# Cross-attention's value products: probabilities stationary in tiles of 32 rows, divided by the sums afterwards, then turned

## The chip, the cores and the metric

One Trainium2 chip, all 8 cores, one launch. The metric is device time in microseconds of the slowest core. Everything is float32; the big weight products are done as three passes over parts that TensorE takes at full rate (a rounded high part and the rest), the attention products as plain float32.

## The reference, cut to what matters

Two layers. Each is a feed-forward block, a token-mixing block, cross-attention into 256 memory tokens with 4 heads of 256, and a second feed-forward block. The change is in the cross-attention alone:

```python
def cross_attend(h, k, v, wq, wo):
    q = (h @ wq).reshape(bsz, L, N_XHEADS, XHEAD_DIM)
    s = einsum('blhd,bmhd->bhlm', q, k) * (XHEAD_DIM ** -0.5)
    pr = softmax(s, axis=-1)
    o = einsum('bhlm,bmhd->blhd', pr, v).reshape(bsz, L, D_MODEL)
    return o @ wo
```

Keys and values of the prompt rows come from `rmsnorm(mem) @ w_kv` (computed on each core, 256 tokens), those of the sample rows from a cache in memory.

## The kernel before, in words

Each core holds R = 112 rows of activations: 94 prompt rows (64 own and 30 of halo), 2 rows of padding, and from row DEC0 = 96 on 16 rows of its own sample stream. All weights pass through every core as 188 units of 1 MB (`UNITS`). SP loads them into a ring of 7 slots `raw` (line 408), and loads unit i into its slot when DVE has finished unit i - 7 (line 407). ACT makes the rounded part `w_hi` of a unit (line 485, or 480 for the `kv` units, which are scaled by the norm's gain), DVE the rest `w_lo` (line 674 or 679), and PE multiplies in `three_passes` (lines 833, 836, 844), 12 matmuls of 512 columns for a unit, 24 for a `kv` unit.

The order of the work is one list, `PLAN`, that all engines walk through; each does what a step asks of it. ACT's and DVE's splits of the weights are put into that walk ahead of the step with the index `HI_BEFORE[unit]` or `LO_BEFORE[unit]`, which are worked out from `PLAN`: unit u is split when the walk has come to the first step that uses unit u - 3 (ACT) or u - 2 (DVE). Each engine is strictly in order, so what it waits for holds back all that comes after.

PSUM is shared out by steps: two banks for groups of 512 columns (`group_bank`, in turn), two for transposes and other turned results (`turn_bank`, in turn), two for the residual's sums, two for `kv`.

Cross-attention of a layer runs like this before the change. `q` is made by rows, copied by ACT into `qp`, turned by PE (`turn_q`, line 852) and scaled by DVE into `q_t` (line 783). POOL issues the load of the cached keys (line 454) earlier, and that of the cached values (line 456, 1 MB into `rows_in`) when the first `turn_q` is done. `score` (line 992) is one half of the heads, 2 of 4: the rows of `q_t` are stationary in tiles of 32 (`TILE`; three tiles against the prompt's keys, one against the cache's), the keys move, 256 columns at a time, and the result lies by rows in a group bank. DVE takes the maxima (line 789), ACT exponentiates into `qp` with the sums beside (line 614), DVE takes reciprocals (792) and scales `qp` (795). `turn_p` transposes the probabilities (line 852), DVE copies them into `p_t` (line 800). `o` (line 1005) has the values stationary, 128 x 128, and moves the turned probabilities, 96 columns against the prompt's values and 16 against the cached ones; its result is turned already, in a turn bank. ACT copies it into `y_hi` (618), DVE makes `y_lo` (line 679), and `proj` multiplies by `xattn_wo`, its four units 58 to 61 in layer 0 and 151 to 154 in layer 1. A `proj` unit is two steps of 6 matmuls; the first half of the columns goes over y's first half (`proj b 0 0`), then its second (`proj b 0 1`).

Between these steps four steps of the `kv` product fill PE, `fill[0]` to `fill[3]`, 12 matmuls each. In layer 0, `fill[1]` ends the values of heads 2 and 3, and `fill[2]` and `fill[3]` are of the next layer; in layer 1, `fill[2]` and `fill[3]` are the second part of the values of heads 2 and 3 (memory tokens 0 to 127, then 128 to 255), each followed by ACT's copy into `kv` (line 573).

The order before, with the weights' splits that fall in it (layer 0):

```
score 0, score 1, fill[1], turn_p 0, | ACT split 60, DVE split 59 | fill[2] first step,
turn_p 1, fill[3], o 0, o 1, | ACT split 61, DVE split 60 | proj 0 0, | ACT 62, DVE 61 | proj 0 1, ...
```

In layer 1 the numbers are 93 higher.

The functions that the diff touches, with the profile's line numbers:

Of the kernel before, what the change touches and what calls it, by code (L numbers as in the profile page):

```python
# [19 lines left out]
P = 128  # L20
# [104 lines left out]
def plan():  # L125
# [9 lines left out]
    for l in range(DEPTH):  # L135
# [36 lines left out]
        yield "turn_p", l, 0  # L172
        yield from fill[2]
        yield "turn_p", l, 1
        yield from fill[3]
        yield "o", l, 0
        yield "o", l, 1
        yield from proj_steps(b + 2, 0, 0)
# [15 lines left out]
GROUPS_512 = [s[:3] for s in PLAN if s[0] in ("in", "z", "q") and s[3] == 0 or s[0] == "score"]  # L194
GROUP_OF = {s: i for i, s in enumerate(GROUPS_512)}
IN_TURN = ("turn_x", "turn_h", "turn_k", "turn_b", "turn_q", "turn_p", "pool", "pool_w", "conv", "o")
# [4 lines left out]
def ends_on_act(step):  # L201

    return step[0] in ("turn_k", "q") or step[0] == "z" and step[2] != 1
# [41 lines left out]
def program(nc, d):  # L245
# [4 lines left out]
    with ctx:  # L250
# [108 lines left out]
        def turn_value(*key):  # L359
            return TURN_OF[key] + 1  # L360
# [56 lines left out]
        def _(pool):  # L417
# [10 lines left out]
            for l in range(DEPTH):  # L428
# [31 lines left out]
                pool.wait_ge(turned, turn_value("o", l, 1))  # L460
# [5 lines left out]
        def _(act):  # L466
# [47 lines left out]
            for place, step in enumerate(PLAN):  # L514
# [6 lines left out]
                if step in TURN_OF and kind in ("turn_x", "turn_h", "turn_k", "pool_w", "conv", "o"):  # L521
                    t = TURN_OF[step]
                    act.wait_ge(turned, t + 1)
                    out = chunks(turn_bank(t))
# [83 lines left out]
                elif kind == "score":  # L608
# [3 lines left out]
                    for c in range(2):  # L612
                        e = 2 * half + c
                        act.activation(qp[0:R, e * HD:(e + 1) * HD], group_bank(g)[0:R, c * NMEM:(c + 1) * NMEM], ACT.Exp,
                                       bias=neg_max[0:R, e:e + 1], accum_out=p_sum[0:R, e:e + 1]).then_inc(group_act, 1)
                elif kind == "o":
# [20 lines left out]
        def _(dve):  # L637
# [63 lines left out]
            for place, step in enumerate(PLAN):  # L701
# [82 lines left out]
                elif kind == "score":  # L784
# [6 lines left out]
                    group_half(2)  # L791
                    own(dve.reciprocal(p_inv[0:R, heads], p_sum[0:R, heads]))
                    for c in range(2):
                        e = 2 * half + c
                        last = dve.tensor_scalar(qp[0:R, e * HD:(e + 1) * HD], qp[0:R, e * HD:(e + 1) * HD],
                                                 p_inv[0:R, e:e + 1], None, ALU.mult)
                    last.then_inc(group_read, 1)
                elif kind == "turn_p":
                    half = step[2]
                    dve.tensor_copy(p_t[:, 4 * half:4 * half + 4, :], out).then_inc(turn_read, 1)  # L800
                elif kind == "o":
                    half = step[2]
# [21 lines left out]
        def _(pe):  # L824
# [29 lines left out]
            for step in PLAN:  # L854
# [56 lines left out]
                elif kind == "proj":  # L911
# [7 lines left out]
                    if attention:  # L919
                        wait_turn(pe, "o", l, part)  # L920
# [51 lines left out]
                elif kind in ("turn_q", "turn_p"):  # L972
# [153 lines left out]
```

## Time and profile before

| what | us |
|---|---|
| time, median of 3 runs | 656.3 (655.75 to 657.1) |
| the profiled execution's own time | 656.12 |
| span of its slowest core, core 0 | 654.5 |
| spans of the 8 cores | 651.0 to 654.5 |
| time outside the span | 1.6 |
| PE busy (core 0) | 619.2 |
| DVE, ACT busy | 517.3, 473.7 |
| HBM traffic of a core | 207.5 MB, 317 GB/s over the span |

The span runs from a core's first instruction to its last. PE is the row of matmuls, PEld that of the weight loads, which lie beside them. A float32 matmul or transpose of the program shows as two records, so a `score` of 16 matmuls shows 32, and an `o` half too. A matmul's record is longer than the distance to the next one, because matmuls are pipelined; distances between starts are the cost. Cross-attention of layer 0 lies between 207 and 250 us, that of layer 1 307 us later.

### The profile page before, as it was taken

How to read it: one execution, taken by the hardware profiler on the slowest of the kernel's cores; microseconds unless marked ns; L12 is line 12 of the kernel's file. 1: busy time of each engine (PE TensorE's matmuls, PEld its weight loads, DVE VectorE, ACT ScalarE, POOL GpSimd, SP SyncE). 2: the span in 40 equal slices, each digit the busy share in tenths (PEclk: the TensorE clock that was granted, in tenths of full speed). 3: DMA queues.
4: the chain of work that ended last, by engine and by line, in shares of the span. 5: the costliest groups of instructions: out<-in, count | busy, mean ns of one | idle time of the engine just before them, and what ended most of it. 6: DMA issues, size and time to landing. Idle time of an engine off the chain costs nothing.

```text
span 654.5 us, 10028 instructions; the slowest of 8 cores (651.0 to 654.5 us)
## 1 busy us (share of the span) xinstructions
PE 619.2 (95%) x2960; PEld 502.9 (77%) x2960; DVE 517.3 (79%) x471; ACT 473.7 (72%) x519; POOL 16.2 (2%) x35
## 2 busy tenths in 40 slices
PE   3897999997999999999999899999999999999996
PEld 2686888876887787888888688888778788788884
DVE  3576887886988658978788778887898947898884
ACT  3867776667869459877667967777787836877774
POOL 0000000010100010000000000000010000000000
PEclk9997999999999999999999899999999999999999
DMA  8999999999999959999999999999999996999980
GB/s 256 330 337 335 337 333 346 327 328 335 336 341 339 339 174 315 333 328 342 347 343 328 327 345 342 342 324 347 336 336 341 332 317 210 312 329 343 347 288 29
DMA packets 30115, 207.52 MB, mean 317 GB/s; under 512 B 3610, under 2 KB 3738, under 8 KB 5744
## 3 DMA queue, kind: packets, MB, share of 16 engines
q1 hardware_dynamic: 28304, 200.74, 91.1%
q0 software_dynamic: 1760, 6.14, 3.0%
q8 instruction: 27, 0.44, 0.3%
q14 instruction: 24, 0.20, 0.1%
HBM read 205.75 MB, written 1.12 MB: 316 GB/s over the span
## 4 chain that ended last, share of the span: by engine, by line
PE 71%; DMA 11%; DVE 7%; ACT 5%; issue 5%; SPq 0%; ACTq 0%; DVEq 0%
PE psum L833 22%; PE psum L836 22%; PE psum L844 21%; DMA raw<-in_weights 11%; PE psum L852 3%; DVE w_lo L679 3%; PE psum L1005 2%; ACT w_hi L480 2%; DVE w_lo L674 1%; ACT w_hi L485 1%; DVE conv L766 1%; PE psum L992 1%; ACT L555 1%; ACT x_hi L530 0%; ACT gate L555 0%
## 5 line engine op out<-in xcount | busy, mean ns | idle before, releaser
L674 DVE TENSOR_TENSOR w_lo<-raw,w_hi 128x2048 fp32r<-128x2048 f32 x172 | 389.8, 2284 | 16.4 <-ACT w_hi L485 9.2
L485 ACT ACTIVATE w_hi<-raw 128x2048 fp32r<-128x2048 f32 x172 | 326.2, 1916 | 36.2 <-DMA raw<-in_weights 25.6
L833 PE MATMUL psum<-w_hi,x_hi 128*128 128x512 f32 x448 | 181.2, 404 | 3.8 <-DVE x_lo L679 3.3
L836 PE MATMUL psum<-w_hi,x_lo 128*128 128x512 f32 x448 | 176.5, 394 | 0.0
L844 PE MATMUL psum<-w_lo,x_hi 128*128 128x512 f32 x448 | 121.7, 394 | 0.0
L833 PEld LDWEIGHTS psum<-w_hi,x_hi 128*128 128x128 f32 x448 | 84.8, 189 | 23.7 <-issue 7.2
L844 PEld LDWEIGHTS psum<-w_lo,x_hi 128*128 128x128 f32 x448 | 85.2, 190 | 18.6 <-issue 0.4
L836 PEld LDWEIGHTS psum<-w_hi,x_lo 128*128 128x128 f32 x448 | 85.0, 190 | 16.0
L833 PE MATMUL psum<-w_hi,y_hi 128*128 128x512 f32 x240 | 94.5, 394 | 0.2 <-issue 0.2
L836 PE MATMUL psum<-w_hi,y_lo 128*128 128x512 f32 x240 | 93.5, 390 | 0.0
L844 PE MATMUL psum<-w_lo,y_hi 128*128 128x512 f32 x240 | 74.0, 389 | 0.0
L833 PE MATMUL psum<-w_hi,m_hi 128*128 128x512 f32 x128 | 52.9, 413 | 12.0 <-ACT w_hi L480 12.0
L679 DVE SCALAR_TENSOR_TENSOR w_lo<-raw,first,w_hi 128x512 fp32r<-128x512 f32 x64 | 43.6, 746 | 14.5 <-ACT w_hi L480 14.5
L833 PEld LDWEIGHTS psum<-w_hi,y_hi 128*128 128x128 f32 x240 | 45.2, 189 | 10.0 <-issue 0.7
L844 PEld LDWEIGHTS psum<-w_lo,y_hi 128*128 128x128 f32 x240 | 45.0, 188 | 9.5
L836 PEld LDWEIGHTS psum<-w_hi,y_lo 128*128 128x128 f32 x240 | 45.2, 188 | 9.0
L836 PE MATMUL psum<-w_hi,m_lo 128*128 128x512 f32 x128 | 51.0, 398 | 0.0
L679 DVE SCALAR_TENSOR_TENSOR y_lo<-psum,y_hi 128x224 fp32r<-128x224 f32 (+1 forms) x48 | 19.7, 410 | 35.0 <-ACT y_hi L618 18.4
L480 ACT ACTIVATE w_hi<-raw,first 128x512 fp32r<-128x512 f32 x64 | 40.8, 715 | 7.7 <-DMA raw<-in_weights 6.8
L562 ACT ACTIVATE y_hi<-psum 128x224 fp32r<-128x224 f32 x44 | 15.6, 356 | 42.0 <-PE psum L852 41.9
L732 DVE SCALAR_TENSOR_TENSOR hidden<-psum,rstd,gate 112x256 f32<-112x256 f32 x44 | 21.3, 483 | 28.9 <-ACT gate L555 28.8
L833 PEld LDWEIGHTS psum<-w_hi,m_hi 128*128 128x128 f32 x128 | 24.6, 192 | 18.1 <-issue 13.5
(100 smaller groups left out, 393.5 us busy)
## 6 DMA issues: line engine op xcount, KB each, us to landing
raw<-in_weights SPq DMA_DIRECT2D x188, 1024.0 KB, 12.2
cache_t<-in_cache_k_t POOLq DMA_DIRECT2D x2, 1024.0 KB, 11.6
first<-in_cache_v POOLq DMA_DIRECT2D x2, 1024.0 KB, 15.2
cache_t<-in_mem SPq DMA_DIRECT2D x1, 1024.0 KB, 15.4
first<-in_first SPq DMA_DIRECT2D x1, 568.0 KB, 3.9
first<-in_first SPq DMA_DIRECT2D x1, 512.0 KB, 10.2
pool_w<-in_pool_w POOLq DMA_DIRECT2D x2, 256.0 KB, 7.4
keys_t<-in_x_t SPq DMA_DIRECT2D x1, 448.0 KB, 19.4
```

The source lines that it names most:

```text
L480: last = act.activation(w_hi[:, i % N_HI, cols], raw[:, i % N_RAW, cols], ACT.Copy, scale=column(mem_gain(i) + c))
L485: last = act.activation(w_hi[:, i % N_HI, :], raw[:, i % N_RAW, :], ACT.Copy)
L555: act.activation(gate[0:R, j % 2, :], group_bank(g)[0:R, 0:HB], ACT.Silu, scale=rstd[0:R, v:v + 1]).then_inc(group_act, 1)
L562: act.activation(h_hi[:, j % H_SLOTS, :, 0:R], out[:, 0:2, :], ACT.Copy).then_inc(turn_act, 1)
L674: last = dve.tensor_tensor(w_lo[:, i % N_LO, :], raw[:, i % N_RAW, :], w_hi[:, i % N_HI, :].bitcast(f32), ALU.subtract)
L679: return dve.scalar_tensor_tensor(out=out, in0=value, scalar=scale, in1=hi.bitcast(f32), op0=ALU.mult, op1=ALU.subtract)
L732: dve.scalar_tensor_tensor(out=hidden[0:R, j % 2, :], in0=group_bank(g)[0:R, HB:2 * HB], scalar=rstd[0:R, v:v + 1], in1=gate[0:R, j % 2, : ...
L833: pe.matmul(out, a_hi, hi[:, cols], start=first, stop=False)
L836: inst = pe.matmul(out, a_lo, hi[:, cols], start=False, stop=False)
L844: inst = pe.matmul(out, a_hi, lo[:, cols], start=False, stop=last)
L852: return pe.transpose(turn_bank(t)[:, c * RC:c * RC + n], rows, ident[0:n, 0:n])
L1005: last = pe.matmul(turn_bank(t)[:, c * RC + rows.start:c * RC + rows.stop], values[:, m, k * P:(k + 1) * P], p_t[:, 4 * half + 2 * (c // 2 ...
```

## The change

The order is another: both `turn_p` come first, then `fill[2]`, `o 0`, `fill[3]`, the new step `turn_o 0`, `o 1`, the first step of `proj 0 0`, `turn_o 1`, the second step of `proj 0 0`.

`o` now has the shape of `score`: the turned probabilities are stationary in tiles of 32 rows, the values move, 256 columns (one head) at a time, and the result is by rows in a group bank. DVE no longer scales the probabilities after the exponential; it takes the reciprocals after its copy of `turn_p` and multiplies by them as it copies `o` from PSUM into `qp`. `turn_o` transposes `qp` on PE (line 852's helper), and ACT's `y_hi` and DVE's `y_lo` come from that. ACT alone now ends a `score` group. POOL's last wait of a layer goes by `o 1`'s group.

With the new list, the splits of the weights fall as follows (layer 0): ACT 60 and DVE 59 after `turn_p 1`, ahead of `fill[2]`; ACT 61 and DVE 60 ahead of `proj 0 0`'s first step, so in DVE's order after the copy of `o 1` and before `turn_o 1`; ACT 62 and DVE 61 ahead of `proj 0 1`. Units and their order are the same.

```diff
--- before.py
+++ after.py
@@ -170,12 +170,16 @@
         yield "score", l, 1
         yield from fill[1]
         yield "turn_p", l, 0
+        yield "turn_p", l, 1
         yield from fill[2]
-        yield "turn_p", l, 1
+        yield "o", l, 0
         yield from fill[3]
-        yield "o", l, 0
+        yield "turn_o", l, 0
         yield "o", l, 1
-        yield from proj_steps(b + 2, 0, 0)
+        part = proj_steps(b + 2, 0, 0)
+        yield part[0]
+        yield "turn_o", l, 1
+        yield part[1]
         yield from proj_steps(b + 2, 0, 1)
         yield from proj_steps(b + 2, 1, 0)
         yield "turn_x", b + 3, 0
@@ -191,16 +195,16 @@
 UNITS = [s for s in PLAN if s[0] in ("in", "z", "q") or s[0] in ("out", "kv", "proj") and s[-1] == 0]
 UNIT_OF = {s: i for i, s in enumerate(UNITS)}
 
-GROUPS_512 = [s[:3] for s in PLAN if s[0] in ("in", "z", "q") and s[3] == 0 or s[0] == "score"]
+GROUPS_512 = [s[:3] for s in PLAN if s[0] in ("in", "z", "q") and s[3] == 0 or s[0] in ("score", "o")]
 GROUP_OF = {s: i for i, s in enumerate(GROUPS_512)}
-IN_TURN = ("turn_x", "turn_h", "turn_k", "turn_b", "turn_q", "turn_p", "pool", "pool_w", "conv", "o")
+IN_TURN = ("turn_x", "turn_h", "turn_k", "turn_b", "turn_q", "turn_p", "pool", "pool_w", "conv", "turn_o")
 TURNS = [s for s in PLAN if s[0] in IN_TURN]
 TURN_OF = {s: i for i, s in enumerate(TURNS)}
 
 
 def ends_on_act(step):
 
-    return step[0] in ("turn_k", "q") or step[0] == "z" and step[2] != 1
+    return step[0] in ("turn_k", "q", "score") or step[0] == "z" and step[2] != 1
 
 
 def ended_of(steps):
@@ -457,7 +461,7 @@
                 pool.wait_ge(kv_read, kv_value(l, 3))
                 pool.dma_start(d["mem_v"][l], kv[0:OUT_ROWS, 0, :]).then_inc(kv_sent, 16)
 
-                pool.wait_ge(turned, turn_value("o", l, 1))
+                pool.wait_ge(group_done, group_value("o", l, 1))
             pool.dma_start(final_gain[0:R, :], d["final_norm"].partition_broadcast(R)).then_inc(gain_loaded, 16)
             pool.wait_ge(kv_sent, 32 * DEPTH)
             pool.wait_ge(state_sent, 64 * DEPTH)
@@ -518,7 +522,7 @@
                         round_mem(units)
                     split(units)
                     units += 1
-                if step in TURN_OF and kind in ("turn_x", "turn_h", "turn_k", "pool_w", "conv", "o"):
+                if step in TURN_OF and kind in ("turn_x", "turn_h", "turn_k", "pool_w", "conv", "turn_o"):
                     t = TURN_OF[step]
                     act.wait_ge(turned, t + 1)
                     out = chunks(turn_bank(t))
@@ -611,9 +615,10 @@
                     act.wait_ge(max_ready, 2 * l + half + 1)
                     for c in range(2):
                         e = 2 * half + c
-                        act.activation(qp[0:R, e * HD:(e + 1) * HD], group_bank(g)[0:R, c * NMEM:(c + 1) * NMEM], ACT.Exp,
-                                       bias=neg_max[0:R, e:e + 1], accum_out=p_sum[0:R, e:e + 1]).then_inc(group_act, 1)
-                elif kind == "o":
+                        last = act.activation(qp[0:R, e * HD:(e + 1) * HD], group_bank(g)[0:R, c * NMEM:(c + 1) * NMEM], ACT.Exp,
+                                              bias=neg_max[0:R, e:e + 1], accum_out=p_sum[0:R, e:e + 1])
+                    last.then_inc(group_copied, 1)
+                elif kind == "turn_o":
                     half = step[2]
                     act.activation(y_hi[:, 4 * half:4 * half + 4, 0:R], out, ACT.Copy).then_inc(turn_act, 1)
 
@@ -788,17 +793,22 @@
                     dve.wait_ge(group_done, g + 1)
                     dve.tensor_reduce(neg_max[0:R, heads], group_bank(g)[0:R, :].rearrange("p (e m) -> p e m", e=2),
                                       axis=AX.X, op=ALU.max, negate=True).then_inc(max_ready, 1)
-                    group_half(2)
-                    own(dve.reciprocal(p_inv[0:R, heads], p_sum[0:R, heads]))
-                    for c in range(2):
-                        e = 2 * half + c
-                        last = dve.tensor_scalar(qp[0:R, e * HD:(e + 1) * HD], qp[0:R, e * HD:(e + 1) * HD],
-                                                 p_inv[0:R, e:e + 1], None, ALU.mult)
-                    last.then_inc(group_read, 1)
                 elif kind == "turn_p":
                     half = step[2]
                     dve.tensor_copy(p_t[:, 4 * half:4 * half + 4, :], out).then_inc(turn_read, 1)
+                    heads = slice(2 * half, 2 * half + 2)
+                    own(dve.reciprocal(p_inv[0:R, heads], p_sum[0:R, heads]))
                 elif kind == "o":
+
+                    l, half = step[1:]
+                    g = GROUP_OF["o", l, half]
+                    dve.wait_ge(group_done, g + 1)
+                    for c in range(2):
+                        e = 2 * half + c
+                        last = dve.tensor_scalar(qp[0:R, e * HD:(e + 1) * HD], group_bank(g)[0:R, c * HD:(c + 1) * HD],
+                                                 p_inv[0:R, e:e + 1], None, ALU.mult)
+                    last.then_inc(group_read, 1)
+                elif kind == "turn_o":
                     half = step[2]
                     turn_half()
                     rest(y_lo[:, 4 * half:4 * half + 4, 0:R], out, y_hi[:, 4 * half:4 * half + 4, 0:R]).then_inc(turn_read, 1)
@@ -917,7 +927,7 @@
 
                         pe.wait_ge(x_done, 2 * (b - 1) + half + 1)
                     if attention:
-                        wait_turn(pe, "o", l, part)
+                        wait_turn(pe, "turn_o", l, part)
                     else:
                         wait_turn(pe, "pool_w" if part else "turn_b", l)
                     ks = range(4 * part + 2 * sub, 4 * part + 2 * sub + 2)
@@ -969,9 +979,9 @@
                     for c in range(4):
                         last = turn(t, c, b_rows[0:R, c * P:(c + 1) * P], R)
                     last.then_inc(turned, 1)
-                elif kind in ("turn_q", "turn_p"):
+                elif kind in ("turn_q", "turn_p", "turn_o"):
                     l, half = step[1:]
-                    wait_group(pe, "q" if kind == "turn_q" else "score", l, half)
+                    wait_group(pe, {"turn_q": "q", "turn_p": "score", "turn_o": "o"}[kind], l, half)
                     for c in range(4):
                         k = 4 * half + c
                         last = turn(t, c, qp[0:R, k * P:(k + 1) * P], R)
@@ -995,16 +1005,19 @@
                 elif kind == "o":
 
                     l, half = step[1:]
+                    g = GROUP_OF["o", l, half]
+                    wait_group(pe, *GROUPS_512[g - 2])
                     wait_turn(pe, "turn_p", l, half)
                     pe.wait_ge(kv_read, kv_value(l, 2 + half))
                     pe.wait_ge(values_loaded, 16 * (l + 1))
-                    for c in range(4):
-                        k = 4 * half + c
-                        for rows, values in ((slice(0, DEC0), kv), (slice(DEC0, R), rows_in)):
-                            for m in range(MT):
-                                last = pe.matmul(turn_bank(t)[:, c * RC + rows.start:c * RC + rows.stop], values[:, m, k * P:(k + 1) * P],
-                                                 p_t[:, 4 * half + 2 * (c // 2) + m, rows], start=m == 0, stop=m == MT - 1)
-                    last.then_inc(turned, 1)
+                    for e in range(2):
+                        cols = slice((2 * half + e) * HD, (2 * half + e + 1) * HD)
+                        for m in range(MT):
+                            for at in range(0, R, TILE):
+                                rows, held = slice(at, min(at + TILE, R)), kv if at < DEC0 else rows_in
+                                last = pe.matmul(group_bank(g)[rows, e * HD:(e + 1) * HD], p_t[:, 4 * half + 2 * e + m, rows],
+                                                 held[:, m, cols], start=m == 0, stop=m == MT - 1)
+                    last.then_inc(group_done, 1)
 
 
 def positions(core):
```

## Rows read from the trace of the kernel before

**Rows 1.** The page of core 0: busy us (share of the span) of each engine, and DMA's share in 40 slices

```profile
PE 619.2 (95%) x2960; PEld 502.9 (77%) x2960; DVE 517.3 (79%) x471; ACT 473.7 (72%) x519; POOL 16.2 (2%) x35
...
DMA  8999999999999959999999999999999996999980
```

**Rows 2.** ACT's waits for weights, 60 to 140 us, then 530 to 655 us (us, times, longest)

```profile
ACT w_hi L485 <- DMA raw<-in_weights: 13.3, 14, 1.8
...
ACT w_hi L485 <- DMA raw<-in_weights: 0.3, 1, 0.3
```

**Rows 3.** PE's timeline in layer 0's attention: start us, us, engine, line, operation

```profile
213.91 0.55 PE L852 MATMUL psum<-mats,qp 112*128 112x112 f32 x4
214.39 0.42 PE L992 MATMUL psum<-keys_t,conv 128*32 128x256 f32 x3
...
216.71 0.42 PE L992 MATMUL psum<-keys_t,conv 128*32 128x256 f32 x3 [0.40 <-DVE conv L783]
...
218.57 0.50 PE L833 MATMUL psum<-w_hi,m_hi 128*128 128x512 f32 x1
...
221.43 0.55 PE L852 MATMUL psum<-mats,qp 112*128 112x112 f32 x4
221.75 0.47 PE L833 MATMUL psum<-w_hi,m_hi 128*128 128x512 f32 x1
...
227.77 0.58 PE L1005 MATMUL psum<-p_t,kv 128*128 128x96 f32 x4
...
234.83 0.48 PE L833 MATMUL psum<-w_hi,y_hi 128*128 128x512 f32 x1
...
236.28 0.39 PE L833 MATMUL psum<-w_hi,y_hi 128*128 128x512 f32 x1
...
237.64 0.39 PE L833 MATMUL psum<-w_hi,y_hi 128*128 128x512 f32 x1
```

**Rows 4.** Layer 0's load of the cached values: issue, then time to landing

```profile
L456 POOL DMA_DIRECT2D first<-in_cache_v x1: 717/717/717, 211.9 to 211.9; - x1
...
DMA to landing us min/median/max: 14.7/14.7/14.7
```

**Rows 5.** Layer 1's load of the cached values, the same view

```profile
L456 POOL DMA_DIRECT2D first<-in_cache_v x1: 730/730/730, 519.1 to 519.1; - x1
...
DMA to landing us min/median/max: 15.7/15.7/15.7
```

**Rows 6.** PE's timeline in layer 1's attention

```profile
528.71 0.55 PE L852 MATMUL psum<-mats,qp 112*128 112x112 f32 x4
...
535.04 0.58 PE L1005 MATMUL psum<-p_t,kv 128*128 128x96 f32 x4
```

**Rows 7.** DVE's timeline in layer 0's attention

```profile
218.64 0.62 DVE L795 TENSOR_SCALAR qp<-qp,p_inv 112x256 f32<-112x256 f32 x2
...
235.73 0.63 DVE L679 SCALAR_TENSOR_TENSOR y_lo<-psum,y_hi 128x448 fp32r<-128x448 f32 x1 [2.95 <-ACT y_hi L618]
236.27 4.48 DVE L674 TENSOR_TENSOR w_lo<-raw,w_hi 128x2048 fp32r<-128x2048 f32 x2
```

**Rows 8.** ACT's copy after layer 1's last value step

```profile
535.36 0.69 ACT L573 ACTIVATE kv<-psum,mem_rstd 128x512 f32<-128x512 f32 x1 [2.47 <-PE psum L844]
```

**Rows 9.** SP's issues of weights between 220 and 240 us: first and last start

```profile
L408 SPq DMA_DIRECT2D raw<-in_weights x2: 327/328/328, 225.0 to 238.6; - x2
```

**Rows 10.** PE's wait between 330 and 400 us; then windows (PEclk, DMA share, GB/s last)

```profile
PE psum L852 <- DVE hidden L732: 2.2, 1, 2.2
...
370.00:375.00 5.00, 3.87 (x13) 3.01 (x14) 4.50 (x5) 5.00 (x6) 0.00 (x0) 0.76 0.97 328
375.00:380.00 5.00, 5.00 (x25) 4.15 (x24) 3.83 (x4) 2.19 (x4) 0.00 (x0) 0.90 1.00 349
...
140.00:170.00 30.00, 26.40 (x117) 20.48 (x116) 22.58 (x24) 23.56 (x29) 1.62 (x2) 1.00 0.98 331
```

**Rows 11.** The page's DMA issues: the cached keys, count, size, median us to landing

```profile
cache_t<-in_cache_k_t POOLq DMA_DIRECT2D x2, 1024.0 KB, 11.6
```

## The prediction, made before the changed kernel was run

> **What bounds the kernel now.** I read the page first: PE is busy 619.2 of 654.5 us, and the DMA engines are full in nearly every slice, with two dips where the two attentions lie [rows 1]. So two resources are near their limit, and one has to ask which of them sets the pace where. ACT's waits answer that. Between 60 and 140 us ACT waits 14 times for weights that have not landed, 13.3 us in all; between 530 and 655 us it waits once, for 0.3 us [rows 2]. From the first attention on, then, PE sets the pace, and the weights are only just in time at the end. Third I read PE's timeline in the attention [rows 3]: it is closed there. Whatever makes PE's steps between the scores and the output projection shorter or longer moves the end by as much, as long as weights keep up. The two dips in DMA are PE's doing: SP may issue a load only when DVE has split an older unit, and between the issue at 225.0 us and the next at 238.6 us [rows 9] DVE had nothing to split, because its next split stands behind `o 1`.
>
> **The change part by part, on core 0, layer 0.** I take one stretch: from the start of the first `turn_p` (221.43 us) to the first matmul of `proj 0 1` (237.64 us), 16.21 us [rows 3]. After it the two kernels do the same.
>
> *PE's own work, if it never waits.* An `o` half costs (234.83 - 227.77) / 2 = 3.53 us now. The new `o` has exactly the shape of `score`: 16 matmuls, 32 stationary columns, 256 moving, four tiles. So it costs what the second score did, from 216.71 to the next block's start at 218.57: 1.86 us. Going into such tiles costs something too: from a transpose to a tiled product it is 214.39 - 213.91 = 0.48 us, to a plain one 221.75 - 221.43 = 0.32, so 0.16 for the entry. A `kv` step is 221.43 - 218.57 = 2.86 us, a `proj` step 236.28 - 234.83 = 1.45 us where it starts afresh. All of these are [rows 3]. The new stretch: two `turn_p` 0.64, `fill[2]` 2.86, entry 0.16, `o 0` 1.86, `fill[3]` 2.86, `turn_o 0` with entry 0.48, `o 1` 1.86, `proj` 1.45, `turn_o 1` 0.32, `proj` 1.45. Sum 13.94, against 16.21: 2.27 us less in each layer.
>
> The Trainium skill (TensorEngine Tiling (Array Packing), Performance Considerations) speaks of up to 4 times the speed where the stationary side has 32 columns or fewer. Taken at its word from today's 3.53 us, a half would cost 0.88, and the sum of both layers would be some 3.9 us lower. The score's row decides for 1.86 us, since it is the same shape in the same kernel.
>
> *Wait 1: the cached values.* `o 0` moves up in the order, in front of `fill[3]` and with no transpose between. It needs the 1 MB of cached values, whose load is issued after `turn_q 0`, and nothing in the change moves that. It lands at 211.9 + 14.7 = 226.6 us [rows 4]. Today `o 0` starts at 227.77, just after. In the new order PE comes to it at 221.43 + 0.64 + 2.86 + 0.16 = 225.09. It waits 1.5 us, and with 0.1 to 0.2 us from landing to first matmul 1.65. In layer 1 the load lands at 519.1 + 15.7 = 534.8 us [rows 5]; `o 0` starts at 535.04 today, again just after it, and in the new order PE would be ready at 528.71 + 3.66 = 532.37 [rows 6]. It can't start before 535.04: 2.67 us of wait. So the load that is just hidden now comes to the surface in both layers. The bounds: 0 if the load lands early enough, and 1.8 and 2.8 us if it lands where it does. The weights that it shares the DMA engines with were issued before it and at the same steps as now, so I take its landing as unchanged.
>
> *Wait 2: DVE's split ahead of the last `y_lo`.* `proj 0 1` needs both parts of y's second half. In DVE's order stand, after `o 1` is done on PE: the copy with the division, twice; then the split of unit 60; then `y_lo` of `turn_o 1`. The division is not in the trace in this form. A pair of 256 columns on SBUF costs 0.62 us, and one operation on 448 columns from PSUM 0.63, so a pair from PSUM lies between 0.62 and 1.26. I take 0.76: 448 columns scaled down to 256 give some 0.42 each, less the overlap that today's pair has. Two splits take 4.48 us, 2.2 each, and `y_lo` costs 0.63 [rows 7]. With 0.2 us for PE's drain and DVE's start and 0.1 for PE's: 0.2 + 0.76 + 2.2 + 0.63 + 0.1 = 3.9 us from the end of `o 1` on PE. PE has 1.45 + 0.32 + 1.45 = 3.22 us of work in that time. It waits 0.7 us, in each layer (bounds 0.5 and 1.2). ACT's `y_hi` is not late: its split of unit 61 is over before.
>
> *Wait 3, in layer 1 alone: the copy of the values.* `fill[3]` there makes values that `o 1` needs. ACT's copy after it ended at 535.36 + 0.69 = 536.05 [rows 8], 1.0 us after the block's end on PE at 535.04 [rows 6]; today `o 0`'s 3.5 us hide that. In the new order only `turn_o 0` (0.48 us) stands between. With 0.1 us of signalling PE waits 0.65 us (bounds 0.5 and 0.8).
>
> *What is hidden.* DVE's scaling after each exponential goes (0.62 us for each half), and the second exponential comes a little sooner: `fill[1]` (2.86 us) covers both, now as before, so nothing is won. The reciprocals move behind the copies of `p_t`; DVE is idle there. The split of unit 59 comes after both turns, 1 to 2 us later, and with it SP's issue of 225.0 us [rows 9]; the DMA engines are full then and run dry only in the slice after, so no load lands later. POOL's loads for layer 1, and the final gain, go out with the end of `o 1` as now, in the dip of DMA. If that cover were gone, each would cost what it takes, under 1 us.
>
> *Sum.* Layer 0: -2.27 + 1.65 + 0.7 = +0.1. Layer 1: -2.27 + 2.67 + 0.7 + 0.65 = +1.75. Together +1.8 us. Against the profiled execution's own 656.12 that is 657.9; the median of the runs is 0.2 higher, so 658.1 us. Weights: `o 1` ends at 225.09 + 1.65 + 1.86 + 2.86 + 0.48 + 1.86 = 233.8 us, the split of unit 60 some 3.2 us later, at 237.0, so in layer 0 loads start again about 1.6 us sooner than at 238.6 [rows 9]; in layer 1, with 1.7 us more of waits, at about the same time as now, and PE is later than now, so the loads don't hold it.
>
> **The rivals.**
>
> *The clock falls after the new wait.* Before 370 us PE waits 2.2 us, and the windows after it show a granted clock of 0.76 and 0.90: (0.24 + 0.10) x 5 / 0.5 = 3.4 us at the lower of its two levels, 1.2 GHz, which costs half of that, 1.7 us [rows 10]. The new wait in layer 1 is longer, 2.67 us, and PE is full before and after it. Against it: between 140 and 170 us PE is idle for 3.6 us in all and the granted clock stays at 1.00 [rows 10]. If it falls on core 0: 658.1 + 1.7 = 659.8 us. The Trainium skill has this as a rule (TensorE: Matmul & The Clock Gate, HAM oscillation — how this bites in real kernels): a wait for a DMA between groups of matmuls can bring the engine back at half clock. By that rule this change does worse than my sum.
>
> *The values land in time, and it is faster.* The one mechanism is the load: the same amount for the keys' cache took 11.6 us [rows 11], not 14.7 and 15.7. Were the values there as quickly, at 223.5 and 530.7 us, wait 1 would vanish in both layers: +1.8 - 1.65 - 2.67 = -2.5 us, 653.8 us. It decides from 1.8 us of earlier landing, taken over both layers. Against it: both landings shown are alike, and nothing that lies ahead of them in the queues changes.
>
> *The small waits are hidden.* If DVE's division is quick and the loads' timing lets `y_lo` and the copy through, waits 2 and 3 (2.05 us together) go: 656.1 us, no change.
>
> *The tiles don't overlap as the scores do.* Two value matrices alternate, as two key matrices do in the scores, so little speaks for it. Without overlap a half of 1.86 us would take four times that, 5.6 us more, and the four halves 22 us more: 680 us.
>
> **How the numbers follow.** My sum 0.40, clock 0.20, small waits hidden 0.17, values in time 0.13, tiles 0.03, something else 0.07. Of the sum's own spread (some 0.7 us around +1.8) a quarter lies under +1.3 us, which is 0.2% of the time and about what a measurement can tell from no change. Slower: 0.30 + 0.20 + 0.03 + half of the rest, some 0.57; within 0.2%: 0.10 + 0.15 and a bit, 0.28; faster 0.15. The range runs from 655.2, between the hidden small waits and the values in time, to 660.2, just over the fallen clock; the values in time and the tiles are left out.
>
> **What would show it.** Right: line of the new `o` at 32 records in 1.9 us, PE idle ahead of `o 0` in both layers, ended by the cached values' load, about 1.6 and 2.7 us; an idle of 0.7 us ahead of `proj 0 1` ended by DVE's `y_lo`, with the split before it; in layer 1 an idle ahead of `o 1` ended by ACT's copy. Wrong: no idle ahead of `o 0`, an earlier landing, records of `o` further apart than the scores', or a time under 655.

## The result, and the profile after

The changed kernel is slower, by a ratio of 1.0044 [1.0031, 1.0058]. That is 2.9 us (2.0 to 3.8 by the interval), where the sum gave 1.8. The medians, 660.0 and 656.4 us, are a little further apart, by 1.0055, which the interval still holds. In some executions, of whichever kernel, the cores of a die show a lower granted clock and take some per cent longer; ratios and medians here are of the executions without that, and of a chip on which there were hardly any of these (experiment 4) only stretches are given. The profiled execution took 658.18 us against 656.12, so 2.1 us more; most runs of the changed kernel were longer than the one that was profiled, and that difference is part of what had to be explained.

The page of the changed kernel (its slowest core is now core 4; rows as in [rows 1], and the first groups of the chain that ended last):

```profile
span 656.6 us, 10068 instructions; the slowest of 8 cores (652.8 to 656.6 us)
PE 616.5 (94%) x2976; PEld 494.4 (75%) x2976; DVE 518.2 (79%) x471; ACT 473.6 (72%) x519; POOL 16.3 (2%) x35
DMA  8999999999999969999999999999999977999980
PE psum L843 21%; PE psum L846 21%; PE psum L854 21%; DMA raw<-in_weights 10%; DMA first<-in_cache_v 5%; PE psum L862 3%; ACT w_hi L484 2%; ACT w_hi L489 1%; DVE w_lo L684 1%; PE psum L1018 1%; DVE w_lo L679 1%; ACT L559 1%; ACT x_hi L534 1%; DVE conv L771 1%; ACT qp L513 0%
```

PE has 2.7 us less to do than in [rows 1] (that was core 0, this is core 4), and the kernel is longer all the same: work left PE and idle time came in. The chain says whose: the load of the cached values (`first<-in_cache_v`) is a link of it, with 5%.

PE's timeline on core 0, the core that the prediction was worked out for, layer 0 (line 843 and 854 are `three_passes`, 862 the transposes, 1018 the new `o`):

```profile
220.66 0.93 PE L862 MATMUL psum<-mats,qp 112*128 112x112 f32 x8
...
223.27 1.07 PE L854 MATMUL psum<-w_lo,m_hi 128*128 128x512 f32 x4
226.15 0.42 PE L1018 MATMUL psum<-kv,p_t 128*32 128x256 f32 x3 [1.81 <-DMA first<-in_cache_v]
...
228.01 0.50 PE L843 MATMUL psum<-w_hi,m_hi 128*128 128x512 f32 x1
...
230.91 0.55 PE L862 MATMUL psum<-mats,qp 112*128 112x112 f32 x4
231.39 0.42 PE L1018 MATMUL psum<-kv,p_t 128*32 128x256 f32 x3
...
233.25 0.50 PE L843 MATMUL psum<-w_hi,y_hi 128*128 128x512 f32 x1
...
234.75 0.55 PE L862 MATMUL psum<-mats,qp 112*128 112x112 f32 x4
235.07 0.48 PE L843 MATMUL psum<-w_hi,y_hi 128*128 128x512 f32 x1
...
237.33 0.47 PE L843 MATMUL psum<-w_hi,y_hi 128*128 128x512 f32 x1 [0.64 <-DVE y_lo L684]
```

Read it by distances between starts. An `o` half costs 228.01 - 226.15 = 1.86 us, against 3.53 in [rows 3]. Two idle times stand in brackets: one ended by the values' load, one by `y_lo`. The stretch is 237.33 - 220.66 = 16.67 us. In layer 1 on the same core:

```profile
528.52 0.93 PE L862 MATMUL psum<-mats,qp 112*128 112x112 f32 x8
...
534.11 0.42 PE L1018 MATMUL psum<-kv,p_t 128*32 128x256 f32 x3 [1.90 <-DMA first<-in_cache_v]
...
540.12 0.42 PE L1018 MATMUL psum<-kv,p_t 128*32 128x256 f32 x3 [0.71 <-ACT kv L577]
...
546.05 0.47 PE L843 MATMUL psum<-w_hi,y_hi 128*128 128x512 f32 x1 [0.63 <-DVE y_lo L684]
```

546.05 - 528.52 = 17.53 us. The third wait is there, ended by ACT's copy of the values. Both stretches together are 34.20 us, against 16.21 and 16.26 on the same core before: +1.73 on core 0.

Both loads of the cached values on core 0, and DVE's timeline behind `o 1`, against [rows 4, 5, 7]:

```profile
L460 POOL DMA_DIRECT2D first<-in_cache_v x2: 720/724/727, 211.1 to 519.0; - x2
...
DMA to landing us min/median/max: 14.9/15.0/15.0
```

```profile
233.47 0.88 DVE L808 TENSOR_SCALAR qp<-psum,p_inv 112x256 f32<-112x256 f32 x2 [0.63 <-PE psum L1018]
234.26 2.28 DVE L679 TENSOR_TENSOR w_lo<-raw,w_hi 128x2048 fp32r<-128x2048 f32 x1
236.46 0.62 DVE L684 SCALAR_TENSOR_TENSOR y_lo<-psum,y_hi 128x448 fp32r<-128x448 f32 x1
```

The load takes 15 us as before, and the split of a weight unit stands between the division and `y_lo`.

**Where the other microsecond is.** Core 0 doesn't set the time; core 4 does. Its timeline has, inside `o 0` of layer 1:

```profile
533.39 0.42 PE L1018 MATMUL psum<-kv,p_t 128*32 128x256 f32 x3 [2.11 <-DMA first<-in_cache_v]
...
533.86 0.38 PE L1018 MATMUL psum<-first,p_t 128*16 128x256 f32 x1
...
534.31 0.63 PE L1018 MATMUL psum<-first,p_t 128*16 128x256 f32 x1
```

A matmul of the same form takes 0.38 us and then 0.63. The windows of core 4 around it (the granted clock is the third number from the end):

```profile
525.00:530.00 5.00, 5.00 (x28) 4.15 (x28) 2.02 (x5) 2.94 (x5) 0.00 (x0) 1.00 1.02 334
530.00:535.00 5.00, 2.89 (x30) 1.88 (x32) 2.29 (x1) 0.69 (x1) 0.00 (x0) 0.93 0.92 305
535.00:540.00 5.00, 5.00 (x27) 3.35 (x20) 0.88 (x2) 0.00 (x0) 0.00 (x0) 0.73 0.60 233
540.00:545.00 5.00, 4.29 (x47) 2.95 (x46) 2.57 (x4) 2.94 (x4) 1.08 (x2) 1.00 0.15 37
```

(0.07 + 0.27) x 5 / 0.5 = 3.4 us at 1.2 GHz instead of 2.4, behind a wait of 2.1 us: 1.7 us lost, and a stretch of 19.32 us. Core 5 has the same in layer 0 (18.75 us). Of the 16 stretches of this execution (8 cores, 2 layers) these two show it; the others lie between 16.14 and 16.77 us in layer 0 and between 16.74 and 17.53 in layer 1. In the kernel before all 16 are 16.21 to 16.26 us.

Averaged over the cores, the span grew from 652.46 to 654.31 us, by 1.85. The stretch of layer 0 grew by 0.56, that of layer 1 by 1.18, and all that lies outside the two by 0.1. So in these two executions the growth of the mean is made in the two stretches. Outside them the clock falls too, behind the kernel's own wait of 2.2 us ahead of 370 us [rows 10]: on four of eight cores in the trace of before (0, 4, 5, 6), on six in this one. That changes from execution to execution, in every kernel, and is a part of the noise.

### The profile page after: what moved, and what is told of

Same layout as the page of the kernel before. It is cut to its first block, busy times and chain, and to the rows that moved or that the text cites. A ratio compares the mean times of both kernels' runs of the same rounds, so it can differ in the third digit from the quotient of the medians.

```text
span 656.6 us, 10068 instructions; the slowest of 8 cores (652.8 to 656.6 us)
## 1 busy us (share of the span) xinstructions
PE 616.5 (94%) x2976; PEld 494.4 (75%) x2976; DVE 518.2 (79%) x471; ACT 473.6 (72%) x519; POOL 16.3 (2%) x35
## 4 chain that ended last, share of the span: by engine, by line
PE 68%; DMA 15%; ACT 7%; issue 5%; DVE 5%; ACTq 0%; SPq 0%; DVEq 0%; POOLq 0%
PE psum L843 21%; PE psum L846 21%; PE psum L854 21%; DMA raw<-in_weights 10%; DMA first<-in_cache_v 5%; PE psum L862 3%; ACT w_hi L484 2%; ACT w_hi L489 1%; DVE w_lo L684 1%; PE psum L1018 1%; DVE w_lo L679 1%; ACT L559 1%; ACT x_hi L534 1%; DVE conv L771 1%; ACT qp L513 0%
## 5 line engine op out<-in xcount | busy, mean ns | idle before, releaser
L679 DVE TENSOR_TENSOR w_lo<-raw,w_hi 128x2048 fp32r<-128x2048 f32 x172 | 390.1, 2284 | 17.1 <-ACT w_hi L489 11.2
L854 PE MATMUL psum<-w_lo,x_hi 128*128 128x512 f32 x448 | 120.3, 390 | 0.0
## 6 DMA issues: line engine op xcount, KB each, us to landing
first<-in_cache_v POOLq DMA_DIRECT2D x2, 1024.0 KB, 15.1
cache_t<-in_mem SPq DMA_DIRECT2D x1, 1024.0 KB, 15.7
```

The source lines that it names most:

```text
L679: last = dve.tensor_tensor(w_lo[:, i % N_LO, :], raw[:, i % N_RAW, :], w_hi[:, i % N_HI, :].bitcast(f32), ALU.subtract)
L854: inst = pe.matmul(out, a_hi, lo[:, cols], start=False, stop=last)
```

## The experiments

Ratios are against the kernel before on the same chip. "Stretch" is the one defined in the prediction: first `turn_p` to the first matmul of `proj 0 1`.

**1. The load issued earlier, in the changed kernel and in the kernel before.**

```diff
-                pool.wait_ge(turned, turn_value("turn_q", l, 0))
                 pool.dma_start(rows_in[:, :, :], d["cache_v"][l]...).then_inc(values_loaded, 16)
```

> The changed kernel, with the load of the cached values issued right behind that of the cached keys, some 15 us sooner. My theory (PE waits for this load ahead of o 0, and that wait is what makes the change slower): the idle ahead of o 0 goes in both layers, and with it the clock's fall behind it; the waits on y_lo (0.7 us a layer) and on ACT's copy (0.7 us, layer 1) stay. Against the kernel before: -2.27 x 2 + 0.7 x 2 + 0.65 = -2.5 us, ratio 0.996. Rival (the load takes the DMA engines' time from the weights, so that ACT waits for weights instead): between 0.999 and 1.004. Rival (the tiled product or the added turn is what costs): about as slow as the changed kernel, 1.004.

> The kernel before, with the values' load issued right behind the keys'. There o 0 starts after the landing anyway, so my theory says no change: ratio 0.999 to 1.001. Rival (the early load costs or helps the weights by itself): more than 0.2% off in either direction, which would then also be in the changed kernel with the early load.

The changed kernel with it: 0.9976 [0.9959, 0.9992]. All stretches fell to 14.74 us in layer 0 and 15.51 in layer 1, and no wait for the values is left. The changed kernel itself was not run on this chip, but the intervals of its ratio on two others (1.0044 above, 1.0076 in experiment 5) lie well above this one. The kernel before with the earlier load: 1.0015 [0.9999, 1.0032], a little above the 0.999 to 1.001 expected, with an interval that touches 1; stretches unchanged at 16.21. So it was wait 1 that turned the gain round, and the kernel before doesn't profit from the earlier load, since there it was hidden already. If anything it costs, and that may be why the changed kernel gained 0.24% and not the 0.4% expected: the load is then under way together with weights (20.9 us from issue to landing, behind the keys' load, in both kernels), and ACT waits for weights, on all eight cores of the changed kernel (0.8 to 2.6 us) and on seven of the kernel before (0.5 to 2.6 us). ACT's waits for weights on core 0, 205 to 250 us, first the changed kernel with the earlier load, then the kernel before with it (us, times, longest):

```profile
ACT w_hi L488 <- DMA raw<-in_weights: 2.5, 2, 2.0
```

```profile
ACT w_hi L484 <- DMA raw<-in_weights: 2.6, 2, 2.5
```

In the changed kernel's own trace that wait isn't there, but for 0.4 us on core 6. New products against old ones, both with the earlier load, by the medians: 658.8 / 661.1 = 0.9966. The stretches' 2.17 us (32.42 - 30.25) would be 0.9967.

**2. The load issued later.** The wait above goes on `turn_q 1` instead of `turn_q 0`.

> The changed kernel, with the load of the cached values issued after turn_q 1 instead of turn_q 0, 3.2 us later. My theory: the idle ahead of o 0 grows by 3.2 us in each layer, so +6.4 us on the changed kernel, ratio to the kernel before about 1.014 or a little more, as the clock falls more often. Rival (the load's landing doesn't set o 0's start, or the load lands as soon because it is served faster later on): under 1.008.

1.0163 [1.0138, 1.0189]; stretches of 21.1 to 23.4 us. Over the 16 stretches the wait for the values is 3.1 us longer than in the changed kernel's trace (4.7 against 1.6 in the mean), as expected, but the stretches are 5.1 us longer; no other wait in them has grown, and the rest is the clock's. The wait for the values on core 0 is 4.8 us in layer 0, and the windows behind it:

```profile
225.00:230.00 5.00, 1.67 (x8) 1.05 (x6) 2.49 (x3) 0.79 (x1) 0.07 (x1) 1.00 0.99 324
230.00:235.00 5.00, 3.54 (x33) 1.57 (x33) 0.00 (x0) 0.00 (x0) 0.00 (x0) 0.66 0.72 278
```

0.34 x 5 / 0.5 = 3.4 us at 1.2 GHz. With waits of 4.1 to 5.3 us the clock fell in all 16 stretches here, and in most of them for twice as long as on this core; in the changed kernel it fell in 2 of 16. So the wait sets the price twice: once by itself and once by the clock, and the second came every time at these lengths.

**3. The new products in the order of before.**

```diff
         yield "turn_p", l, 0
-        yield "turn_p", l, 1
         yield from fill[2]
-        yield "o", l, 0
+        yield "turn_p", l, 1
         yield from fill[3]
-        yield "turn_o", l, 0
+        yield "o", l, 0
         yield "o", l, 1
+        yield "turn_o", l, 0
```

> The changed kernel in the old order: turn_p 0, fill[2], turn_p 1, fill[3], o 0, o 1, and then turn_o 0, proj 0 0's first step, turn_o 1, its second step. The load of the values stays where it is. My theory: o 0 now comes after the landing (227.9 against 226.6 us), so wait 1 goes, and ACT's copy is hidden behind o 0 in layer 1; but nothing stands between turn_o 0 and the projection, so PE waits there for turn, y_hi and y_lo, some 1.5 to 1.7 us a layer. Sum some 15.3 against 16.2 us a layer: -1.8 us, ratio 0.997. Rival (the order doesn't matter, the tiled product costs): 1.004.

1.0008 [0.9992, 1.0024]: no change, where I had expected a gain. The stretch is 15.88 us where the clock stays up, 0.33 less than before; I had counted on 0.9. The wait for the copy is gone, and of that for the values 0.2 and 0.3 us are left in two of 16 stretches; but the turns now stand back to back with the projection, and PE waits ahead of it. Core 0, layer 0:

```profile
234.80 0.47 PE L843 MATMUL psum<-w_hi,y_hi 128*128 128x512 f32 x1 [1.62 <-DVE y_lo L684]
...
236.27 0.55 PE L862 MATMUL psum<-mats,qp 112*128 112x112 f32 x4
...
238.44 0.47 PE L843 MATMUL psum<-w_hi,y_hi 128*128 128x512 f32 x1 [0.23 <-DVE y_lo L684]
```

A product whose result is by rows needs division, turn, and two copies before it can be used. The division of `o 0` is hidden here, behind `o 1`; turn, `y_hi` and `y_lo`, with no other work for PE between them, cost the 1.6 us. In 4 of its 16 stretches the clock fell too (17.1 us), behind this wait, and none of its waits in the stretch is longer.

**4. Four kernels, by their stretches alone.** The changed kernel again; the load a little earlier; that load with one of DVE's splits later; and PE kept busy inside wait 1 by five matmuls whose results are overwritten.

```diff
-                pool.wait_ge(turned, turn_value("turn_q", l, 0))
+                pool.wait_ge(group_done, group_value("q", l, 0))
```

```diff
-    return awaited_of_act(step) or step[0] == "turn_x" or step[0] == "out" and step[2] == NJ - 1
+    return (awaited_of_act(step) or step[0] in ("turn_x", "turn_o") or step[0] == "out" and step[2] == NJ - 1
+            or step[0] == "proj" and step[1] % 4 == 2 and step[2:] == (0, 0, 0))
```

```diff
+                    if half == 0:
+                        for _ in range(5):
+                            pe.matmul(group_bank(g), m_hi[:, 0, 0:P], m_hi[:, 0:2, :]..., start=True, stop=True)
                     pe.wait_ge(values_loaded, 16 * (l + 1))
```

> The changed kernel once more, as the measure for the three beside it. 1.003 to 1.006; from the first turn_p to proj 0 1, 16.1 to 16.8 us in layer 0 and 16.7 to 17.6 in layer 1 where the clock stays up, 2 us more where it falls behind the wait on the cached values.

> The changed kernel with the values' load issued when q's first group is done, some 4 us sooner than now instead of 15. My theory: it lands at about 222 and 530.5 us, 2 to 3 us before o 0 wants it, so the wait goes as in the run with the early load, but the load stands in the weights' way less. Stretch 14.7 and 15.5 us, ratio to the kernel before 0.995 to 0.998, better than the early load by up to 0.15%. Rival (it lands too late after all): some idle ahead of o 0 left, stretch over 15 us in layer 0. Rival (any move of this load costs weights as much): as the early load.

> As e5_values_mid, and DVE's split of the weights ahead of proj 0 0 is moved behind turn_o 1, so that y_lo comes first. My theory: the wait of 0.7 us ahead of proj 0 1 goes in both layers, stretch 14.0 and 14.8 us. What it brings at the end is the question: the split frees a slot for the weights some 1.7 us later, so the loads start again that much later, and the end of layer 1 hangs on them. If PE sets the end: another -1.4 us. If the weights do (ACT waits for weights more, at 600 to 640 us): no gain or a loss against e5.

> The changed kernel, in which PE runs five throwaway matmuls of 512 columns (1.1 us, their result is overwritten) into o 0's bank just before it waits for the cached values. They lie inside the wait. My theory (besides the wait itself, the clock falls behind it on some cores, and the slowest core is often such a one): the clock doesn't fall there any more, the stretches are those without a fall (16.1 to 17.6 us), and the time is 0.5 to 1.5 us under the changed kernel's. Rival (the clock's part is nothing, or waits don't bring it down): no difference from the changed kernel, or clock falls as often. Rival (the added matmuls reach beyond the wait): slower.

Stretches: 14.9 to 17.5 us for the changed kernel (none of the 16 with a fall to 1.2 GHz); 14.74 and 15.5 to 16.0 with the load a step earlier, about what the much earlier load gave; 14.34 and 15.1 to 15.3 with the split later as well, where 14.0 and 14.8 had been expected; 15.9 to 17.6 with the wait filled. So wait 2, of 0.64 us idle, gave back only 0.40 when the split was taken out of its way.

**5. The same questions, and all three remedies, on another chip.** The third remedy is that `o 1` waits for the values of tokens 0 to 127 first and for those of 128 to 255 ahead of the matmuls that need them:

```diff
-                    pe.wait_ge(kv_read, kv_value(l, 2 + half))
...
+                            pe.wait_ge(kv_read, kv_value(l, 2 + half) - (MT - 1 - m if e == 0 else 0))
```

> The changed kernel beside the three others of this call, on a chip of its own. 1.003 to 1.006; stretches as in the first trace, 16.1 to 16.8 us in layer 0 and 16.7 to 17.6 in layer 1 where the clock stays up.

> The changed kernel with the values' load issued when q's first group is done, 4 us sooner. Stretches 14.74 and 15.51 us (16.21 in the kernel before), so by PE alone 2.2 us less than the kernel before and 4 us or more less than the changed one. If PE sets the end: ratio 0.995 to 0.998. If the weights already set it: 0.998 to 1.000.

> The changed kernel with five throwaway matmuls of 512 columns on PE inside its wait for the cached values, overwritten afterwards. The wait's end stays, so stretches 15.9 to 17.6 us; my theory is that the clock falls less often behind it, and the time is 0.5 to 1.5 us under the changed kernel's beside it. Rival (the clock's part is nothing): the same time as the changed kernel.

> As e9, with DVE's split behind turn_o 1, and o 1 waiting for the values of the first 128 memory tokens and of the last 128 apart, so that its first 8 records run before ACT's last copy is there. By the waits: stretch 14.3 us in layer 0, 14.7 in layer 1 (0.4 and 0.8 under e9's), and if PE sets the end 1.2 us less than e9, ratio 0.993 to 0.996. Rival: DVE's later split makes the loads start again some 1.5 us later in both layers, the end hangs on the weights, and nothing of the 1.2 us arrives.

| kernel | ratio | stretches of layer 0 / 1, mean of 8 cores |
|---|---|---|
| changed, again | 1.0076 [1.0057, 1.0095] | 16.44 / 18.54 |
| changed, wait filled | 1.0036 [1.0020, 1.0051] | 16.59 / 17.46 |
| load a step earlier | 0.9967 [0.9946, 0.9988] | 14.78 / 15.53 |
| all three | 0.9948 [0.9930, 0.9966] | 14.34 / 14.59 |

The changed kernel again came out above the 1.003 to 1.006 expected: its waits for the values in layer 1 were longer here, up to 2.6 us.

*The clock.* In the changed kernel's trace here the clock fell on four of eight cores in layer 1 (19.4 to 19.9 us), each time behind a wait of 2.3 to 2.6 us; a wait of 2.5 us in layer 0 of core 7 and one of 2.4 in layer 1 of core 0 went by without. Core 3, PE's first `o` record and two windows:

```profile
533.94 0.55 PE L1018 MATMUL psum<-kv,p_t 128*32 128x256 f32 x3 [2.63 <-DMA first<-in_cache_v]
```

```profile
530.00:535.00 5.00, 2.37 (x18) 1.45 (x20) 2.29 (x1) 0.69 (x1) 0.00 (x0) 0.91 0.99 304
535.00:540.00 5.00, 5.00 (x35) 3.21 (x28) 0.88 (x2) 0.00 (x0) 0.00 (x0) 0.75 0.49 192
```

With the wait filled, the load lands no sooner, and PE still stands before it, but idle for less (1.9 us at most, on most cores under 1). Core 2 of that kernel (line 1014 is the five matmuls):

```profile
533.67 1.29 PE L1014 MATMUL psum<-m_hi 128*128 128x512 f32 x5
536.18 0.42 PE L1021 MATMUL psum<-kv,p_t 128*32 128x256 f32 x3 [1.21 <-DMA first<-in_cache_v]
```

```profile
530.00:535.00 5.00, 4.96 (x27) 3.84 (x25) 3.68 (x5) 2.08 (x2) 0.00 (x0) 1.00 0.98 349
535.00:540.00 5.00, 3.82 (x40) 2.69 (x41) 0.87 (x2) 0.00 (x0) 0.00 (x0) 1.00 0.88 343
```

The clock stays up, there and in all 16 stretches. Work that is thrown away made the kernel shorter by 0.4%, 2.6 us, with intervals that don't touch; 0.5 to 1.5 us had been expected. The two profiled executions alone don't show it: their slowest cores have spans of 657.6 and 657.7 us. The runs do: those of the changed kernel lie at 659.2 to 662.1 us with the middle at 661.3, those with the wait filled at 657.5 to 659.3 but for one. How much of the 2.6 us is the clock's is not shown: the two stretches together are 0.9 us shorter in the mean of the eight cores (34.98 and 34.05), which is what four falls of 1.7 us make on a mean of eight, and how the slowest core turns that into more stays open.

*The remedies.* A step earlier is all that the load needs to leave no wait; its 0.9967 and the much earlier load's 0.9976 have intervals that overlap, so that it also spares the weights is not shown. PE's timeline of that kernel, core 0, layer 0:

```profile
219.72 0.93 PE L862 MATMUL psum<-mats,qp 112*128 112x112 f32 x8
...
223.34 0.42 PE L1018 MATMUL psum<-kv,p_t 128*32 128x256 f32 x3
...
232.20 0.48 PE L843 MATMUL psum<-w_hi,y_hi 128*128 128x512 f32 x1
...
234.46 0.47 PE L843 MATMUL psum<-w_hi,y_hi 128*128 128x512 f32 x1 [0.64 <-DVE y_lo L684]
```

The stretch is 14.74 us. The last `proj` step in it is 2.26 us long, where it is 1.45 without a wait, so an idle time of 0.64 us costs 0.81; take that off, and 14.74 - 0.81 = 13.93 us are left for PE's own work. With all three, on core 1, PE and then DVE:

```profile
231.37 0.55 PE L863 MATMUL psum<-mats,qp 112*128 112x112 f32 x4
...
233.55 0.47 PE L844 MATMUL psum<-w_hi,y_hi 128*128 128x512 f32 x1 [0.23 <-DVE y_lo L685]
```

```profile
230.09 0.87 DVE L809 TENSOR_SCALAR qp<-psum,p_inv 112x256 f32<-112x256 f32 x2 [0.63 <-PE psum L1019]
232.67 0.62 DVE L685 SCALAR_TENSOR_TENSOR y_lo<-psum,y_hi 128x448 fp32r<-128x448 f32 x1 [1.71 <-ACT y_hi L624]
```

DVE is idle for 1.7 us and `y_lo` is still late, since now ACT's `y_hi` ends its wait: behind the split lay the next thing, the chain from turn to `y_hi` to `y_lo`. This is why a wait of 0.81 us gave back 0.40. All three together make 653.4 us out of 656.5 in the medians, a ratio of 0.9948, which beats both kernels. Stretches and time agree: 32.4 - 28.9 = 3.5 us, and 0.52% of 656.5 is 3.4. A rival had been that the weights would hold the end; they don't.

## Why the prediction was right, and what was too small

- **PE's own work, -2.27 us a layer: right.** 13.94 us forecast; 13.93 measured, in the kernel where nothing but wait 2 is left. The score's row was the right price, 1.86 us for a half. The Trainium skill (TensorEngine Tiling (Array Packing), Theoretical Speedup) speaks of up to 4 times where the small dimension is 32 or less; these rows show 3.53 / 1.86 = 1.9 times.
- **Wait 1: right in place and cause, its size only roughly.** On core 0 it cost 16.67 - 14.74 = 1.93 us in layer 0 (forecast 1.65) and 17.53 - 15.51 = 2.02 in layer 1 (forecast 2.67). The load was issued at the same point and took 15.0 us in both, where the trace of before had 14.7 and 15.7. One load's duration, read once, was good to 0.7 us, no better: over the cores the idle time runs from 1.1 to 2.3 us. That it is this load, and worth this much, the kernels with the earlier load show.
- **Wait 2, 0.7 us: it cost 0.81.** The division's pair takes 0.88 us, not 0.76. Its cause was the split, but only for half of it: the prediction said that `y_hi` is not late, and with the split away it is `y_hi` that leaves 0.4 us of the wait.
- **Wait 3, 0.65 us: 0.7 idle on every core, 15.51 - 14.74 = 0.77 by the stretch.**
- **Issues of weights in layer 0, 1.6 us sooner: 1.2.** The next issue behind `o 1` came at 236.6 us, 15.9 us into the stretch, where it had been 17.2 [rows 3, 9]. Nothing hung on it.
- **Sum on core 0, +1.8 us: +1.73, and that it fits to a tenth is luck.** Layer 0 grew by 0.46 us where 0.1 was forecast, layer 1 by 1.27 where 1.75 was: wait 1 was taken too short in the one and too long in the other, and waits 2 and 3 some 0.1 us too short each.
- **The step that was too small is the last one, from core 0 to the time.** The fall of the clock stood among the rivals, with a chance of 0.20 and "if it falls on core 0". Its price was about right: 3.4 us at the lower clock, 1.7 us, at either place. But it isn't a thing that happens or not: it happens on some of the eight cores in each execution (2 of 16 stretches in one trace, 4 of 16 in another), and the slowest core is the time. So it belonged in the sum, with the slowest core in mind: the result, +2.9 us, lies between the sum and the rival (+3.5), and on the other chip, at 1.0076, above the rival. The spans of the compared runs show the step itself: in the changed kernel the slowest core lies 3.2 us above the mean of the eight on either chip, in the kernel before 2.2 on the chip of experiment 5, and there the mean grew by 3.1 us and the slowest core by 4.1. The clock behind wait 1 is not all of that distance: it is some 3 us in the kernel with the early load too, whose trace has no such fall left (2.4 in the kernel before beside it). The row that said so was there: the kernel's own wait of 2.2 us before 370 us, after which the clock had fallen [rows 10]. I read it on one core; over the cores it falls there on four of eight. The rule of the Trainium skill (TensorE: Matmul & The Clock Gate, HAM oscillation — how this bites in real kernels), a wait for a DMA between groups of matmuls that brings the engine back at half clock, agrees with the traces where the waits are long: at 4 us and more the clock fell every time. It fell as well behind waits that no DMA ended: the 1.6 us for `y_lo` of experiment 3, and the 2.2 us ahead of 370 us, which DVE ends.
- **The other rivals.** Values in time was no case of this kernel, and was made one by an earlier load: 0.9967 and 0.9976, so 2.2 and 1.6 us less than before, where 2.5 was forecast. The small waits were not hidden, and the tiles overlap: a half takes 1.86 us in 30 of the 32 halves of the trace, and 2.34 and 2.78 in the two in which the clock fell.

What stays open: whether the earliest load really costs the kernel before something (its interval touches 1), how much of the difference between the two chips is the number of cores on which the clock falls (each has one trace), and what decides whether it falls behind a wait of some 2 us: waits of the same length did and did not bring it down.

## What to carry to other kernels

A faster product moves its own start forward, so ask first what it will then wait for: here 1.86 us for 3.53 was real wherever the clock stayed up, and a load that had been just hidden took it back and more, until it was issued one step earlier. Price a new wait of some two microseconds on PE twice: by its length, and by half of the time at the lower clock that may come behind it (1.7 us here); and for a time that is the slowest of eight cores, ask how often over all cores, not whether on one. When the cause of a wait is taken away, look for what ends just before it and will now set the wait: 0.81 us of wait gave 0.40.

## What the runs showed of the hardware

- The granted clock fell behind single waits of about 2 us in an otherwise full PE: in none of 16 stretches where no idle time was over 0.9 us (load a step earlier), in 4 of 16 with 1.6 us, in 2 and 4 of 16 with 1.1 to 2.6 us, and in all 16 with over 4 us. In the two traces with 1.1 to 2.6 us it fell behind none of the 24 waits under 2 us and behind six of the eight over it. Behind the 2.2 us wait ahead of 370 us, which every kernel here has, it fell in 44 of 80 cases (eight cores, ten traces). With five matmuls inside the wait it stayed up in all 16, with up to 1.9 us still idle.
- A fall lasted 3.4 us behind the waits of some 2 us, and 6.8 us in 12 of the 16 stretches behind those over 4 us.
- An idle time in PE's row is less than what the wait costs: 0.64 us in the row, 0.81 by the distance between starts.
- DVE takes 0.88 us for two multiplications of 112 x 256 by a column of reciprocals (the division) from PSUM, 0.62 for two on SBUF [rows 7].
